# The first key tile ahead of the token columns, in the transfers and on TensorE

## The diff under test

The first key tile (`T_K`) is fetched as soon as the first half of x is there, ahead of both halves of `tokw`. On TensorE eight warm-up products instead of two follow the first turned block, then the second block is turned at once, the first key tile is multiplied for all 256 tokens, and the token columns follow in one piece.

```diff
+            sp.wait_ge(sem("x0_in"), 16)
+            sp.dma_start(slot(T_K), stream[T_K]).then_inc(sem(f"slot{place(T_K)}_in"), 16)
             for first, ahead in ((4, "x0_in"), (0, "x1_in")):
                 sp.wait_ge(sem(ahead), 16)
                 sp.dma_start(tokw_s[:, first:first + 4, :], tokw[:, first:first + 4, :]).then_inc(sem(f"tokw{first}_in"), 16)
-            for n in range(N_TILES):
+            for n in range(T_K + 1, N_TILES):
...
             turned(0, 4)
             turned(0, 0)
-            awake(2)
+            awake(8)
+            turned(1, 4)
+            turned(1, 0)
+            pe.wait_ge(sem("hT_ready"), 4)
+            project(3, T_K)
             by_token(0, 4)
-            turned(1, 4)
             by_token(0, 0).then_inc(sem("tok_done"), 1)
-            turned(1, 0)
             by_token(1, 4)
             by_token(1, 0).then_inc(sem("tok_done"), 1)
...
-            project(3, T_K)
             project(4, T_K + 1)
```

## What the kernel has to compute

```python
h = rms_norm(x, norm_mix)
proj = h @ w_in
qkv, z, beta_in, a_in, q_n, kv_n, gate_n, merge = jnp.split(proj, _split_points(), axis=-1)
qkv = jax.nn.silu(causal_depthwise_conv(qkv, conv_w))
...
ka = l2_normalize(ka.reshape(b, s, GDN_HEADS, GDN_DK).transpose(0, 2, 1, 3))
beta = jax.nn.sigmoid(beta_in.astype(jnp.float32)).transpose(0, 2, 1)
g = (-jnp.exp(a_log.astype(jnp.float32))
     * jax.nn.softplus(a_in.astype(jnp.float32) + dt_bias.astype(jnp.float32))).transpose(0, 2, 1)
```

## The kernel as it stood

| | |
|---|---|
| time, median of 3 | 280.75 us (279.41 to 283.03) |
| profiled execution | 281.91 us; span of its slowest core 280.1 us |
| TensorE busy | 187.1 us, 67% of the span |
| VectorE busy | 151.3 us, 54% |
| read and written | 78.36 MB, mean 280 GB/s |
| four warm-up records on TensorE | start 10.75 us, 0.85 us |
| bias product | start 23.79 us, 0.65 us |

### Its profile

One profiled execution on the slowest core, in us unless ns is written; L12 is line 12 of the kernel. 1 busy time (PEld: TensorE's weight loads), 2 busy tenths in 40 slices (PEclk: granted clock), 3 DMA queues, 4 the chain that ended last, 5 costly groups with the idle time before them and its releaser, 6 DMA issues.

```text
span 280.1 us, 5556 instructions; the slowest of 8 cores (270.6 to 280.1 us)
## 1 busy us (share of the span) xinstructions
PE 187.1 (67%) x2287; PEld 132.2 (47%) x2287; DVE 151.3 (54%) x403; ACT 69.0 (25%) x183; POOL 78.8 (28%) x81
## 2 busy tenths in 40 slices
PE   7499999799957999599898877043303653333333
PEld 7377897687645879478795665000000100000000
DVE  0614664799893543222633339484797854544462
ACT  1511358311254223334231101430203100000003
POOL 3510300491664300000000014635302854453000
PEclk9779999999999689979979999555555555555555
DMA  6799999559999999993607963999999999999980
GB/s 140 212 274 335 338 335 348 215 156 272 326 307 352 338 349 294 300 365 108 227 0 219 313 244 99 316 296 315 356 340 330 340 346 337 345 335 352 332 365 19
DMA packets 17706, 78.36 MB, mean 280 GB/s; under 512 B 2173, under 2 KB 2693, under 8 KB 13712
## 3 DMA queue, kind: packets, MB, share of 16 engines
q1 hardware_dynamic: 12096, 43.36, 47.5%
q0 software_dynamic: 5040, 34.14, 36.1%
q10 hardware_dynamic: 544, 0.50, 0.7%
HBM read 77.85 MB, written 0.14 MB: 278 GB/s over the span
## 4 chain that ended last, share of the span: by engine, by line
PE 41%; DMA 31%; DVE 12%; issue 9%; ACT 3%; POOL 2%; DVEq 0%; POOLq 0%
PE ps L365 38%; DMA arena<-in_experts,arena 21%; DMA ring<-in_stream 6%; DMA arena<-in_x 2%; DMA arena<-in_tokw 2%; POOL arena L1658 1%; DVE arena L1186 1%; PE ps L388 1%; DVE arena L1469 1%; DVE arena L1471 1%; DVE arena L1472 1%; DVE small L1240 0%; PE ps L415 0%; ACT L938 0%; ACT arena L906 0%
## 5 line engine op out<-in xcount | busy, mean ns | idle before, releaser
L365 PE MATMUL ps<-arena 128*32 128x256 f32 (+9 forms) x628 | 73.6, 418 | 48.2 <-DVE arena L1537 42.9
L365 PEld LDWEIGHTS ps<-arena 128*32 128x32 f32 (+4 forms) x628 | 42.5, 158 | 77.4 <-DVE arena L1537 67.1
L365 PE MATMUL ps<-ring,arena 128*32 128x128 f32 (+3 forms) x960 | 35.7, 284 | 30.0 <-DVE arena L1537 16.9
L365 PE MATMUL ps<-arena,ring 128*128 128x256 f32 x192 | 48.4, 406 | 0.6 <-ACT arena L907 0.6
L1552 DVE CUSTOM_DVE_ANT_0 arena<-arena 128x1024 f32<-128x1024 f32 x28 | 34.3, 1224 | 22.2 <-DMA arena<-in_experts,arena 22.2
L1658 POOL DMA_INDIRECT arena<-in_experts,arena x28 | 34.6, 1235 | 35.3 <-PE ps L365 21.6
L365 PEld LDWEIGHTS ps<-ring,arena 128*32 128x32 f32 (+1 forms) x960 | 25.5, 112 | 38.7 <-DVE arena L1537 20.5
L365 PEld LDWEIGHTS ps<-arena,ring 128*128 128x128 f32 x192 | 37.6, 202 | 7.2 <-ACT arena L907 1.1
L1120 ACT ACTIVATE arena<-arena 128x1 f32<-128x1 f32 x32 | 6.5, 204 | 70.7 <-DVE arena L1552 70.7
L1186 DVE SCALAR_TENSOR_TENSOR arena<-arena,small 128x256 f32<-128x256 f32 x24 | 11.6, 485 | 18.5 <-ACT arena L907 17.9
L1646 POOL COPY arena<-arena 128x1024 f32<-128x1024 f32 x1 | 1.2, 1165 | 47.5 <-DVE arena L1445 47.5
(11 more groups left out here) (266 smaller groups left out, 233.3 us busy)
## 6 DMA issues: line engine op xcount, KB each, us to landing
ring<-in_stream SPq DMA_DIRECT2D x72, 512.0 KB, 16.5
arena<-in_stream SPq DMA_DIRECT2D x6, 512.0 KB, 7.7
arena<-in_tokw SPq DMA_DIRECT2D x2, 592.0 KB, 6.0
arena<-in_x SPq DMA_DIRECT2D x2, 512.0 KB, 7.3
arena<-in_experts,arena POOLq DMA_INDIRECT x28, 18.6
cst<-in_consts ACTq DMA_DIRECT2D x1, 281.0 KB, 10.9
arena<-bias_scratch POOLq DMA_DIRECT2D x4, 64.0 KB, 6.4
msk<-in_masks POOLq DMA_DIRECT2D x1, 144.0 KB, 7.9
```

The source lines that it names most:

```text
L365: return pe.matmul(o, lhsT, rhs, start=start, stop=stop, skip_group_check=True)
```

## A guess before measuring

TensorE was taken to bound the kernel where the change acts; warm-up, key tiles, token columns and gate values summed to a third key tile 2.6 us later, about 2.8 us at the end: 283.5 us, between 280.4 and 286.0.

## On the chip

The kernel now needs 0.92% more time.

On the chip of the first comparison the change took 1.0092 times the time of before, 95% interval [1.0054, 1.013]: 0.92% slower, which on the median of before in those runs, 279.98 us, is 2.6 us. The median of all runs of the change, 286.14 us, is no measure of it, as in about half of them the cores of one die ran at a lower clock; the ratio leaves these out, and with them three runs of 285.69 to 289.31 us in which no core's mean clock was under 0.766, so that 0.92% is rather too low than too high.

What follows compares the result with a forecast made beforehand.

Steps and rivals of the forecast that it cites:

- That the early key tile buys nothing: Opening: the first key tile's convolution starts no earlier, behind VectorE's gate values; its earlier release gains nothing while the ring fills.
- That the gate values come late and hold up the third key tile by 2.6 us: Opening: gate values ready at 33.8 us against 28.5, so the third key tile starts 2.6 us later than before.
- the warm-up at the low clock: Opening on TensorE: four warm-up records took 0.85 us, so sixteen take 3.4 us and end near 14.2.
- the token columns: After the first key tile: 2.2 + 2.2 + 4.15 us at the full clock, ending near 29.0 against 23.9.
- the step from 2.6 us there to 2.8 at the end: From the third key tile, 2.6 us later, to the kernel's end, which about 2.8 us reach.
- That no later slack takes a delay back: After the opening: transfers idle between 50 and 60 us only for lack of free tiles; about 2.8 us reach the end.
- That the six added warm-up products cost only their own time: Opening on TensorE: six warm-up products are the only added arithmetic; no later effect of them was given.
- The way to no loss: Clock up by 13 us, turned columns ready at 15.3, VectorE's delay absorbed in transfer waits from 72 us: 280.3 us.

Runs made afterwards that it cites:

- The two other kernels with the new order and no added instructions: The change with 2 instead of 8 middle warm-up products, 1.0093 times before; and with 12 at the start and 6 in the middle, 1.0129 times before.

## Looking back

### Why the size was right and most of the reason was not

The kernel became 0.9% slower, 2.6 us, about as much as the 2.8 us forecast. That the size matched was luck: it was forecast for a delay at the opening that was mostly not there, and on a second chip the same change took 1.020 times the time of before [1.0116, 1.0285]. The main cause is that the six extra warm-up products are 24 more TensorE instructions, and these move the places where TensorE stands still for its next block of instructions. Put into the kernel before without any new order, they made it 1.0187 times as slow [1.0098, 1.0276]; taken out of the change, with the warm-up kept by two wide products in place of eight narrow ones, they gave back 3.13 of 3.85 us, uncertain by some 2 us, on cores 4 to 7 of the second chip (278.66 to 275.53 us; before 274.81). At the two places near 110 and 120 us a core stood still for 1.8 us on average before, 3.4 to 4.3 in the three traces with the added instructions, and 2.3 to 2.8 in the three traces of the new order without them.

- **That the early key tile buys nothing**, as VectorE computes the gate values before any convolution, was right. VectorE waited 11.98 us for the token columns and started its first convolution only after the gate values, at 29.95 us on core 2, although the tile's product had been there since 17.6 us.
- **That the gate values come late and hold up the third key tile by 2.6 us** failed in its size. The mechanism is there: TensorE waited 0.52 us for them. But the cumulative sums just ahead of the third tile came 0.6 us later than before (23.8 against 23.2 us after x, mean over cores), not 2.6. Two terms were wrong. The larger is the opening: I took the warm-up at the low clock, 3.4 us for sixteen records, from core 5, the slowest one; it was the core with its clock down at that point and among the latest of the eight. It took 1.95 us on five of six cores (2.80 on the sixth), and the key tile started 7.3 to 8.6 us after x, mean 7.7, not 9.2. The other is the token columns, put at 8.55 us as a sum of single rows; in one piece they took 7.8. The sum was also a little off in itself: its terms put the gate values at 33.6 us, not 33.8, which is 2.2 us behind the 31.38 of before, and the step from 2.6 us there to 2.8 at the end has no term.
- **That no later slack takes a delay back** failed. After 0.7 us lost at the reduction of the key squares the change was 2.6 us ahead of before near 94 us after x. The moved instruction blocks can have a part in that gain too: three more such stops lie between 71 and 95 us, and together they took 5.0 us per core before and 3.9 after the change. With the six products added in the old order they took 4.4 us, and that kernel was 1.3 us ahead there. How much of either gain this explains is not shown. In the other kernels with the new order a delay was carried on in one and mostly taken back in another, so it is no rule either way.
- **That the six added warm-up products cost only their own time** was the step that hid the cause. They were counted as filling of a gap, which they were: without them the first key tile took 5.80 us instead of 3.72, and the change was as slow, 1.0093 [1.0046, 1.014], by another way. But 100 us later TensorE stopped for 1.38 to 3.60 us in place of 0 to 1.31 at the second of two stops. The three cores with 3.06 to 3.60 us went on at 1.2 GHz, and on one of them the next three groups took 9.3 us instead of 5.1. Such stops stood in the trace of the kernel before as well, up to 3.14 us on core 5 at 118.79 us, put down to "issue"; the prediction had no term for what moves them. The stretch from near 100 us of the span to the first expert gather took 68.8, 66.7 and 67.3 us in the three traces with the added instructions (two of the change, one of the old order), and 62.4 to 64.1 in the four without.
- **The way to no loss**, a longer warm-up that brings the clock up and a delay that is absorbed where TensorE waits for transfers, came true in its first part, and the delay was gone near 94 us after x. That waits for transfers took it up is not shown. The kernel still lost, by the stops.

Why the stop at the new place is longer: in the old place, the 126 records between the stops hold one more product of 128x256 by eight records, 1.99 us, and in the new one 12 small records take its place; the block is used up sooner and TensorE waits longer for the next. From one restart to the next are 7.5 and 7.8 us (114.08 to 121.56 on core 0 before, 110.31 to 118.13 on core 3 after), but the work in between is 6.2 us in the one and 4.2 in the other. The next block's 16 KB packet began only 4.6 and 5.1 us after the restart. A core without a stop had its block early: on core 3 before, the packet for the first place had landed at 110.82 us, and TensorE passed it at 114.78. These are readings of traces; what sets the time at which a block's packet begins was not tried.

What the new order costs by itself is small and not told from nothing: 0.7 us on four cores of one chip. The two other kernels with the new order and no added instructions were 1.0093 and 1.0129 times as slow as before, but both opened at a lower clock, so they do not settle it.

### What to carry to other kernels

Instructions are not free where they cost no time: adding or taking out some early ones moves every later crossing of an instruction block, and in a stretch of small products a crossing can be a stop of some microseconds, as here. When a trace shows TensorE idle by "issue" in the middle of a run of like products, count the records to the next such place, and when comparing two variants keep the number of instructions ahead of such stretches the same, as with wide warm-up products for narrow ones. And cost an opening from all cores, not from the slowest: its clock may have been the exception.

### What the runs showed of the hardware beyond what I expected

- Stops for instructions came 126 product records apart at the two places, 252 instructions with the weight loads, each ending 1.0 to 1.6 us behind a 16 KB packet of the instruction queue. After the change they took up to 3.60 us, on core 3 with the transfer engines at a share of 1.00 around it; some cores had none.
- A stop of 3.60 us was followed by a granted clock of 0.50; at the second place of the kernels without added instructions stops of 1.31 and 1.05 us were followed by products at the full clock (1.99 us for eight records of 128x256).
- With the stops moved in the old order, cores of one execution spread from 153.8 to 168.1 us in reaching the first expert gather, where before it was 156.8 to 161.7: a change that hurts a mean core by about 3 us hurt the slowest by 5.
